# A decoder trunk with experts: weight tiles cut 4 blocks by 1024 columns instead of 8 by 512, down tiles with rows 4p + k, gate and up of two slabs at once

## The chip, the core and the metric

The kernel runs on one core of a Trainium2 chip. The metric is the device time of one execution in microseconds. Three runs of the kernel before took 1360.49 to 1362.25 us, their median is 1360.89.

## What is computed

Two residual layers on x of 256 tokens by 1024, all in float32. The first has a mixer (gated spatial MLP and dilated attention, from one projection by w_in_ab of 2816 columns) and a dense SwiGLU of width 2816. The second has a mixer (block-sparse attention and a short convolution) and eight SwiGLU experts of width 3584, of which each token takes two. The change lies in the experts, and in two places of the first layer.

```python
def swiglu(h, wg, wu, wd):
    return (jax.nn.silu(h @ wg) * (h @ wu)) @ wd

def moe_swiglu(h, router_w, wg, wu, wd):
    logits = jnp.einsum('bsd,de->bse', h, router_w, preferred_element_type=jnp.float32)
    top_val, top_idx = lax.top_k(logits, TOP_K)
    gates = jax.nn.softmax(top_val, axis=-1)
    gate = jnp.einsum('bske,bsk->bse', jax.nn.one_hot(top_idx, N_EXPERTS, dtype=jnp.float32), gates).astype(h.dtype)
    out = jnp.zeros_like(h)
    for e in range(N_EXPERTS):
        out = out + gate[..., e:e + 1] * swiglu(h, wg[e], wu[e], wd[e])
    return out
```

## The kernel before, in words

**Engines and order.** Each engine has its own program in `decoder_trunk`, written out by hand; they meet by semaphores alone. SP issues all loads of weights, TensorE (PE) multiplies, ScalarE (ACT) and VectorE (DVE) prepare operands and empty PSUM, POOL gathers token rows and adds results.

**The ring.** Every weight goes through `raw_ring`: RING = 7 slots of 2 MB (128 partitions by TILE = 4096 floats). The `slot_loaded` semaphores tell that a tile has landed. A tile is consumed in four units of 1024 floats per partition.

**The stages.** The first layer's mixer lasts to about 105 us, its dense FFN to 300, the second layer's mixer and router to 422. Then come the experts:
- *Job 0* (422 to 541 us): one expert for up to 128 tokens. To multiply with full precision, each unit is split: ACT writes `w_hi` (L457), DVE the remainder `w_lo` (L462), and TensorE makes six matmuls per unit (L876 and L877 with `w_hi`, L881 with `w_lo`). A job has 21 tiles, 84 units. Up to SPLITS = 4 units are split ahead.
- *The pair stage* (541 to 985 us): two pairs of experts, each expert with up to 64 tokens. Two tiles of two experts are multiplied side by side, unsplit, straight from the ring (L1534 gate and up, L1530 down); one *step* is such two tiles, 4.194 MB in four DMAs of half a tile (`pair_loads`, L636). A pair has 21 steps.
- *The last jobs* (985 to 1357 us): a loop of jobs like job 0 (`job_loads`, L604), three of which are executed here.

**The steps of a job or pair.** An expert's 3584 hidden columns are cut into SLABS = 7 slabs of SLAB = 512. The list `job_steps` orders the 21 tiles on all engines; a step is (kind, slab), with g for gate, u for up, d for down:

```python
job_steps = [("g", 0), ("u", 0), ("g", 1), ("u", 1)]
for i in range(2, SLABS):
    job_steps += [("g", i), ("u", i), ("d", i - 2)]
job_steps += [("d", SLABS - 2), ("d", SLABS - 1)]
```

`expert_tile` (L606) cuts the tile out of DRAM. A gate or up tile is 8 blocks of 128 rows by 512 columns, so a partition gets eight pieces of 2 KB from rows of 3584 floats. A down tile is 512 whole rows of 1024 floats: block k holds rows 128k + p, four pieces of 4 KB for partition p.

When gate of a slab is complete in PSUM, ACT writes its silu to `moe_silu` (L2073 in a pair, L2102 in a job), and DVE multiplies it with up into `moe_h` (`gate_times_up`, L2706, 128x512). Two slabs together are transposed by TensorE (`transpose_h`, L1495), and copied by ACT and DVE: `moe_hT_hi` and `moe_hT_lo` in a job (L2045, L2694), `moe_hT_full` in a pair. Blocks of 128 columns of `moe_h`, transposed, meet the down tile's blocks k. Behind the last gate step DVE also transposes the next job's gathered rows (L2668), and before the last down step it splits them (`xg_lo`, L2676). In job 0 DVE has the tables of the routing to make between its splits as well (`ranked`, `gates`, `job_map` and others; L2775 is a reduction of the last).

**In the first layer** the last two units of the V projection (`project(U_V4L + 1, first["out_ab"], 0, 5)`, L1451; four blocks of 128 input rows for two token tiles each) end on banks 2 and 3 of PSUM. In `attention` the first pair of scores goes to banks 0 and 1; the second goes to 2 and 3 and waits until ACT and DVE have copied V out of them (L1765, L2299). The scores of a pair are L1041, transposes of probabilities L1059.

**Addresses.** `act_hi`, `act_lo` and, 64 bytes lower, `ffn_in_hi` and `ffn_in_lo` start at R0 = place[0] + PHASE + 256 (L231). The dense FFN's first matmuls (L870 to L872) hold 128x128 of `ffn_in` as weights and stream 256 columns.

## Time and profile before

| | |
|---|---|
| median of 3 runs | 1360.89 us |
| profiled execution | 1363.64 us, span 1361.9 us |
| TensorE busy | 1220.5 us, 90% |
| VectorE busy | 753.6 us, 55% |
| ScalarE busy | 649.7 us, 48% |
| GpSimd busy | 93.0 us, 7% |
| DMA | 432.67 MB, mean 318 GB/s |
| span in tenths, pair stage | TensorE 6 to 7, VectorE 0, DMA 9 |
| span in tenths, last jobs | TensorE 9, VectorE 9, DMA 9 |

The profile is of one execution, whose own time stands beside its span; the 1.7 us between them lie around it. Shares are means over stages with different limits, so the stages are read one by one. In a wait, "X <- Y" says that X was idle until Y ended; "SPq" is a wait in SP's own queue. The row of a group gives busy time, mean of one instruction, and the idle time before it with what ended it.

### The profile page before, as it was taken

The numbers are of one execution on the slowest core, as the hardware profiler recorded it, in microseconds if no ns is written. First come the engines' busy times: TensorE is split into PE (matmuls) and PEld (weight loads), VectorE is DVE, ScalarE is ACT, GpSimd is POOL, SyncE is SP. The second block draws the span as 40 slices with busy tenths as digits, with TensorE's granted clock in tenths as the row PEclk, the third lists the DMA queues.
The fourth block names the chain that finished last, engine by engine and source line by source line (L and its number), as shares of the span: only waits on it lengthen the run. The fifth ranks groups of instructions, "written<-read, shape, count | busy, mean of one in ns | idle before, by whom it ended". The sixth has DMA issues, their size and how long they took to land.

```text
span 1361.9 us, 16728 instructions
## 1 busy us (share of the span) xinstructions
PE 1220.5 (90%) x6153; PEld 862.7 (63%) x6153; DVE 753.6 (55%) x1009; ACT 649.7 (48%) x828; POOL 93.0 (7%) x114
## 2 busy tenths in 40 slices
PE   9999999999999999976767677667789999999998
PEld 7888999988878788322222222222268888888886
DVE  6876555567969998000000000000079999999998
ACT  5676444446858777000000000000067787778776
POOL 1010000000140050200000200000020002001100
PEclk9999999999999999999999899999999999999999
DMA  9934543542766999999999999999999999999992
GB/s 344 367 139 172 186 155 124 190 159 101 256 233 236 351 373 329 324 394 394 393 393 407 364 385 394 395 395 395 403 366 393 396 380 380 394 397 367 390 399 96
DMA packets 186030, 432.67 MB, mean 318 GB/s; under 512 B 7084, under 2 KB 15040, under 8 KB 185968
## 3 DMA queue, kind: packets, MB, share of 16 engines
q1 hardware_dynamic: 182480, 422.82, 83.1%
q0 software_dynamic: 3488, 9.01, 2.8%
q8 instruction: 41, 0.67, 0.2%
q14 instruction: 21, 0.17, 0.0%
HBM read 424.63 MB, written 8.93 MB: 318 GB/s over the span
## 4 chain that ended last, share of the span: by engine, by line
PE 63%; SPq 30%; DMA 2%; issue 2%; DVE 2%; ACT 1%; DVEq 0%; ACTq 0%
SPq L636 28%; PE psum L881 14%; PE psum L877 13%; PE psum L876 13%; PE psum L870 6%; PE psum L872 5%; PE psum L871 5%; DMA raw_ring<-in_moe_w_gate 2%; SPq L604 2%; PE psum L1534 1%; PE psum L1495 1%; DMA x_residual<-in_x 1%; DVE w_lo L462 0%; PE psum L911 0%; PE psum L1073 0%
## 5 line engine op out<-in xcount | busy, mean ns | idle before, releaser
L462 DVE TENSOR_TENSOR w_lo<-raw_ring,w_hi 128x1024 fp32r<-128x1024 f32 x338 | 403.2, 1222 | 53.1 <-ACT w_hi L457 49.5
L457 ACT ACTIVATE w_hi<-raw_ring 128x1024 fp32r<-128x1024 f32 x339 | 355.3, 1060 | 117.3 <-PE psum L881 85.6
L1534 PE MATMUL psum<-raw_ring,xg_full 128*64 128x512 f32 x896 | 207.9, 607 | 82.4 <-DMA raw_ring<-in_moe_w_gate 46.1
L1534 PEld LDWEIGHTS psum<-raw_ring,xg_full 128*64 128x64 f32 x896 | 70.2, 139 | 215.7 <-issue 207.4
L444 DVE TENSOR_TENSOR w_lo<-raw_ring,w_hi 128x1024 fp32r<-128x1024 f32 x124 | 151.8, 1230 | 80.3 <-ACT w_hi L436 79.4
L2706 DVE TENSOR_TENSOR moe_h<-moe_silu,psum 128x512 f32<-128x512 f32 x42 | 28.7, 684 | 287.4 <-PE psum L1534 271.4
L876 PE MATMUL psum<-w_hi,xg_hi 128*128 128x512 f32 x448 | 178.6, 399 | 5.6 <-ACT w_hi L457 5.5
L436 ACT ACTIVATE w_hi<-raw_ring 128x1024 fp32r<-128x1024 f32 x124 | 130.9, 1059 | 103.4 <-PE psum L872 73.1
L877 PE MATMUL psum<-w_hi,xg_lo 128*128 128x512 f32 x448 | 177.0, 395 | 0.0
L2073 ACT ACTIVATE moe_silu<-psum 128x512 f32<-128x512 f32 x14 | 8.4, 597 | 343.4 <-PE psum L1534 343.4
L881 PE MATMUL psum<-w_lo,xg_hi 128*128 128x512 f32 x448 | 141.5, 397 | 1.3 <-DVE w_lo L462 1.2
L1530 PE MATMUL psum<-raw_ring,moe_hT_full 128*64 128x512 f32 x448 | 102.7, 597 | 40.1 <-DMA raw_ring<-in_moe_w_down 40.1
L1530 PEld LDWEIGHTS psum<-raw_ring,moe_hT_full 128*64 128x64 f32 x448 | 35.0, 136 | 106.4 <-issue 106.4
L876 PEld LDWEIGHTS psum<-w_hi,xg_hi 128*128 128x128 f32 x448 | 84.1, 188 | 27.3 <-issue 4.0
L881 PEld LDWEIGHTS psum<-w_lo,xg_hi 128*128 128x128 f32 x448 | 83.7, 188 | 23.5 <-DVE w_lo L462 3.7
L877 PEld LDWEIGHTS psum<-w_hi,xg_lo 128*128 128x128 f32 x448 | 84.3, 188 | 19.4
L876 PE MATMUL psum<-w_hi,moe_hT_hi 128*128 128x512 f32 x224 | 89.1, 398 | 0.0
L877 PE MATMUL psum<-w_hi,moe_hT_lo 128*128 128x512 f32 x224 | 88.5, 395 | 0.0
L870 PE MATMUL psum<-ffn_in_hi,w_hi 128*128 128x256 f32 x288 | 81.2, 282 | 0.0
L872 PE MATMUL psum<-ffn_in_hi,w_lo 128*128 128x256 f32 x288 | 80.9, 281 | 0.0
L871 PE MATMUL psum<-ffn_in_lo,w_hi 128*128 128x256 f32 x288 | 80.9, 281 | 0.0
L881 PE MATMUL psum<-w_lo,moe_hT_hi 128*128 128x512 f32 x224 | 70.6, 396 | 0.0
(346 smaller groups left out, 1567.4 us busy)
## 6 DMA issues: line engine op xcount, KB each, us to landing
raw_ring<-in_moe_w_gate SPq DMA_DIRECT2D x28, 2048.0 KB, 19.5
...
raw_ring<-in_moe_w_up SPq DMA_DIRECT2D x56, 1024.0 KB, 14.3
...
raw_ring<-in_ffn_w_gate SPq DMA_DIRECT2D x5, 2048.0 KB, 10.9
...
```

The costliest lines, as they stand in the source:

```text
L444: dve.tensor_tensor(part(wl, u, w), raw_unit(u), part(wh, u, w).bitcast(F32), ALU.subtract).then_inc(lo_ready, 1)
L457: act.activation(wh[:, v % SPLITS, :], moe_raw(i, q), ACT.Copy).then_inc(hi_ready, 1)
L462: dve.tensor_tensor(wl[:, v % SPLITS, :], moe_raw(i, q), wh[:, v % SPLITS, :].bitcast(F32), ALU.subtract).then_inc(lo_ready, 1)
L636: sp.dma_start(dst[:, ks, :], src[:, ks, :]).then_inc((pair_first_halves(j, v)[0], slot_loaded[slot])[half], 16)
L870: pe.matmul(out_, sh, mh_, start=start, stop=False)
L871: pe.matmul(out_, sh, ml_, start=False, stop=False)
L872: return pe.matmul(out_, sl, mh_, start=False, stop=stop)
L876: pe.matmul(out_, sh, mh_, start=start, stop=False)
L877: return pe.matmul(out_, sl, mh_, start=False, stop=False)
L881: return pe.matmul(out_, sh, ml_, start=False, stop=stop)
L1530: mm = pe.matmul(ps[rows, 6 + r, :], mh_full[:, i % 2, q, rows], weights, start=i == 0 and q == 0, stop=i == SLABS - 1 and q == 3)
L1534: mm = pe.matmul(ps[rows, b, :], xg_full[:, k, rows], weights, start=k == 0, stop=k == KD - 1)
```

## The change

**Groups of two slabs.** The 7 slabs become groups (0, 1), (2, 3), (4, 5) and (6). A gate or up step is now (kind, group, part): of a group of two slabs, part 0 holds the first four blocks of 128 rows, part 1 the last four, each with 1024 columns, so a partition gets four pieces of 4 KB. Slab 6 keeps eight pieces of 2 KB. The order is g, g, u, u of a group, then the two downs of the group before. A job still has 21 tiles of the same 2 MB.

**Down tiles.** `expert_tile` takes rows 4p + k for block k: a partition gets four adjacent rows, 16 KB in one piece in a job and 8 KB in each half tile of a pair. The columns of `moe_h` follow: DVE writes column 4f + c of a slab to place 128c + f.

**Once for a group.** silu and the product with up are made once for a group, over 128x2x512 and 128x2x128x4; waits on `silu_ready` and `h_ready` count groups (TURNS) instead of slabs. In job 0 the start waits for the parts of `xg_lo` in the new order, and the routing tables stand at other steps.

**Attention of the first layer.** The last V unit is cut in two: its blocks 0 and 1 before `attention`, 2 and 3 behind the second pair of scores, which now uses banks 5 and 7. The copies of V out of PSUM stand later: on ACT between the second and third exp, on DVE behind the first four maxima. ACT's `split_hi` of the output projection's fourth unit stands behind exp(7).

**Address.** R0 lies 32 bytes lower.

In the SP program of pair 1, from a gate step on, before (ISA rows move no data, waits among them):

```order
L636 DMA raw_ring<-in_moe_w_gate 128x4x512
L636 DMA raw_ring<-in_moe_w_up 128x4x512 x4
L636 DMA raw_ring<-in_moe_w_down 128x2x1024 x2
L636 ISA
L636 DMA raw_ring<-in_moe_w_down 128x2x1024
```

and the same engine and place with the change:

```order
L659 DMA raw_ring<-in_moe_w_gate 128x2x1024
L659 DMA raw_ring<-in_moe_w_up 128x2x1024 x8
L659 DMA raw_ring<-in_moe_w_down 128x2048 x2
L659 ISA
L659 DMA raw_ring<-in_moe_w_down 128x2048
```

Each step keeps its four DMAs of half a tile; two up steps now follow each other, and a half tile of down is one run of 2048 floats for each partition.

In the DVE loop of the last jobs, around the product of silu and up, before:

```order
L462 TENSOR_TENSOR w_lo<-raw_ring,w_hi 128x1024
L2699 ISA
L2706 TENSOR_TENSOR moe_h<-moe_silu,psum 128x512
L461 REGISTER_ALU
L462 TENSOR_TENSOR w_lo<-raw_ring,w_hi 128x1024
```

and with the change:

```order
L462 TENSOR_TENSOR w_lo<-raw_ring,w_hi 128x1024
L2738 ISA
L2746 TENSOR_TENSOR moe_h<-moe_silu,psum 128x2x128x4
L461 REGISTER_ALU
L462 TENSOR_TENSOR w_lo<-raw_ring,w_hi 128x1024
```

The product stays ahead of the last split of its up tile; there are four of them in a job instead of seven, three with twice the elements.

In the PE program of the first layer, the end of the V projection and the scores, before:

```order
L876 MATMUL psum<-w_hi,act_hi 128x256
L877 MATMUL psum<-w_hi,act_lo 128x256
L881 MATMUL psum<-w_lo,act_hi 128x256 x8
L1041 MATMUL psum<-kT,qT 128x128 x12
L1025 MATMUL psum<-p_uv,gmlp_wT 128x64 x8
L1041 MATMUL psum<-kT,qT 128x256 x6
```

and with the change:

```order
L904 MATMUL psum<-w_lo,act_hi 128x256 x4
L1081 MATMUL psum<-kT,qT 128x128 x12
L899 MATMUL psum<-w_hi,act_hi 128x256
L900 MATMUL psum<-w_hi,act_lo 128x256
...
L904 MATMUL psum<-w_lo,act_hi 128x256 x4
L1062 MATMUL psum<-p_uv,gmlp_wT 128x64 x8
L1081 MATMUL psum<-kT,qT 128x256 x6
```

Twelve of the unit's 24 matmuls now stand between the first two pairs of scores (L1081, twelve matmuls) and the spatial gating (L1062).

The diff, cut to its core:

```diff
-        R0 = place[0] + PHASE + 256
+        R0 = place[0] + PHASE + 224
...
-        job_steps = [("g", 0), ("u", 0), ("g", 1), ("u", 1)]
-        for i in range(2, SLABS):
-            job_steps += [("g", i), ("u", i), ("d", i - 2)]
-        job_steps += [("d", SLABS - 2), ("d", SLABS - 1)]
-        TURNS = (SLABS + 1) // 2
+        groups = [tuple(range(i, min(i + 2, SLABS))) for i in range(0, SLABS, 2)]
+        TURNS = len(groups)
+        job_steps = []
+        for g, slabs in enumerate(groups):
+            for kind in ("g", "u"):
+                job_steps += [(kind, g, part) for part in range(len(slabs))]
+            if g > 0:
+                job_steps += [("d", i, 0) for i in groups[g - 1]]
+        job_steps += [("d", i, 0) for i in groups[-1]]
+        turn_steps = {job_steps.index(("g", g + 1, 0)): g for g in range(TURNS - 1)}
+        LAST_TURN = job_steps.index(("d", SLABS - 2, 0))
+        LAST_GATE, LAST_UP = job_steps.index(("g", TURNS - 1, 0)), job_steps.index(("u", TURNS - 1, 0))
+
+        def projected(v, q, r):
+
+            kind, g, part = job_steps[v]
+            b = 0 if kind == "g" else 2
+            if len(groups[g]) == 2:
+                return b + r, 4 * part + q
+            return b, 2 * q + r
+
+        def group_complete(v):
+
+            kind, g, part = job_steps[v]
+            return kind != "d" and part == len(groups[g]) - 1
...
-        score_banks = [(0,), (1,), (2,), (3,), (0, 1), (2, 3), (0, 1), (2, 3)]
+        score_banks = [(0,), (1,), (5,), (7,), (0, 1), (2, 3), (0, 1), (2, 3)]
...
-            def expert_tile(e, kind, s, slot):
-
+            def expert_tile(e, v, slot):
+
+                kind, g, part = job_steps[v]
                 if kind == "d":
-                    src = moe_w_down[0, e, s * SLAB:(s + 1) * SLAB, :]
-                    dst = raw[:, slot, :].rearrange("p (k f) -> p k f", k=4)
+                    nrow, rows = 4, "(p k)"
+                    src = moe_w_down[0, e, g * SLAB:(g + 1) * SLAB, :]
                 else:
+                    n = len(groups[g])
+                    nrow, rows = KD // n, "(k p)"
                     w = moe_w_gate if kind == "g" else moe_w_up
-                    src = w[0, e, :, s * SLAB:(s + 1) * SLAB]
-                    dst = raw[:, slot, :].rearrange("p (k f) -> p k f", k=KD)
+                    c = groups[g][0] * SLAB
+                    src = w[0, e, part * nrow * P:(part + 1) * nrow * P, c:c + n * SLAB]
+                dst = raw[:, slot, :].rearrange("p (k f) -> p k f", k=nrow)
                 if len(src.shape) == 3:
-                    return dst, src.rearrange("o (k p) f -> p (o k) f", p=P)
-                return dst, src.rearrange("(k p) f -> p k f", p=P)
+                    return dst, src.rearrange(f"o {rows} f -> p (o k) f", p=P)
+                return dst, src.rearrange(f"{rows} f -> p k f", p=P)
...
+            def last_v_rows(first_row, end_row):
+
+                u = U_V4L + 1
+                _, r0, n, _, w = units[u]
+                parts = [(r, tt, slice(tt * P, tt * P + P)) for r in range(first_row, end_row) for tt in range(TT)]
+                pe.wait_ge(hi_ready, u + 1)
+                for r, tt, sl in parts:
+                    by_high(ps[:, 2 + tt, 0:w], act_hi[:, r0 + r, sl], act_lo[:, r0 + r, sl], part(wh, u, w)[:, r, :], False)
+                pe.wait_ge(lo_ready, u + 1)
+                for r, tt, sl in parts:
+                    mm = by_low(ps[:, 2 + tt, 0:w], act_hi[:, r0 + r, sl], part(wl, u, w)[:, r, :], r0 + r == KD - 1)
+                if end_row == n:
+                    mm.then_inc(unit_used, 1)
...
                     if p >= 2:
                         pe.wait_ge(max_ready, 2 * p)
+                    if p == 2:
+                        pe.wait_ge(proj_act, 6)
+                        pe.wait_ge(v_last, 1)
...
                 scores_pair(0)
-                pe.wait_ge(proj_act, 6)
-                pe.wait_ge(v_last, 1)
                 scores_pair(1)
+                last_v_rows(2, 4)
...
             heads_T(3, 6)
-            project(U_V4L + 1, first["out_ab"], 0, 5)
+            last_v_rows(0, 2)
...
+            def buffers_free(j, v):
+
+                kind, g, part = job_steps[v]
+                if g > 0 and part == 0 and kind != "d":
+                    pe.wait_ge(silu_ready if kind == "g" else h_ready, TURNS * j + g)
...
+                        if v < 2:
+                            k = projected(v, q, 0)[1]
+                            if m is None and k % 2 == 0:
+                                pe.wait_ge((first_pair_lo, xg_lo_ready)[k // 2 % 2], k // 4 + 1)
+                            elif m is not None and k % 4 == 0:
+                                pe.wait_ge(xg_lo_ready, 2 * s + (k // 4 + 1))
...
-                for n in range(4):
-                    exp(n)
+                exp(0)
+                exp(1)
+                act.wait_ge(unit_used, first["out_ab"])
+                act.activation(pv[:, 0, 512:QW], ps[:, 2, 0:QW - 512], ACT.Copy, scale=small[:, RS:RS + 1]).then_inc(proj_act, 1)
+                exp(2)
+                exp(3)
...
                 exp(7)
+                split_hi(act, first["out_ab"] + 3)
...
+            def gate_silu(j, g):
+
+                if g > 0:
+                    act.wait_ge(h_ready, TURNS * j + g)
+                n = len(groups[g])
+                act.activation(msg[:, 0:n, :], ps[:, 0:n, :], ACT.Silu).then_inc(silu_ready, 1)
...
                     maximum(n)
+                dve.wait_ge(unit_used, first["out_ab"])
+                dve.tensor_scalar(pv[:, 1, 512:QW], ps[:, 3, 0:QW - 512], small[:, RS + 1:RS + 2], None, ALU.mult).then_inc(v_last, 1)
                 inverse(0, 4)
...
-            def gate_times_up(j, v, i, s):
-
-                dve.wait_ge(silu_ready, SLABS * j + (i + 1))
+            def gate_times_up(j, v, g, s):
+
+                dve.wait_ge(silu_ready, TURNS * j + (g + 1))
                 if s is None:
                     dve.wait_ge(pair_step_used, pair_steps_before(j) + v + 1)
                 else:
                     dve.wait_ge(unit_used, s * JOB_UNITS + (U_MOE + 4 * v + 4))
-                if i >= 2:
-                    dve.wait_ge(hT_done, TURNS * j + i // 2)
-                dve.tensor_tensor(mh[:, i % 2, :], msg[:, i % 2, :], bank(2 + i % 2), ALU.mult).then_inc(h_ready, 1)
+                if g > 0:
+                    dve.wait_ge(hT_done, TURNS * j + g)
+                n = len(groups[g])
+                dve.tensor_tensor(mh[:, 0:n, :].rearrange("p n (c f) -> p n f c", c=4),
+                                  msg[:, 0:n, :].rearrange("p n (f c) -> p n f c", c=4),
+                                  ps[:, 2:2 + n, :].rearrange("p n (f c) -> p n f c", c=4), ALU.mult).then_inc(h_ready, 1)
...
+                        if kind == "u" and group_complete(v) and w == 4 * v + SPLITS + 3:
+                            gate_times_up(j, v, g, s)
```

## Rows read from the trace of the kernel before

**Rows 1.** Table of queues: the queue that SP feeds; packets, MB, share of 16 engines.
```profile
q1 hardware_dynamic: 182480, 422.82, 83.1%
```

**Rows 2.** Stretches: us, busy PE, PEld, DVE, ACT, POOL, clock, DMA share, GB/s.
```profile
500.00:520.00 20.00, 20.00 (x88) 16.09 (x87) 17.97 (x17) 15.40 (x16) 5.85 (x7) 1.00 0.82 313
600.00:700.00 100.00, 69.18 (x308) 24.34 (x306) 2.76 (x4) 2.39 (x4) 0.00 (x0) 1.00 1.04 394
1060.00:1080.00 20.00, 20.00 (x87) 16.13 (x86) 18.16 (x17) 15.47 (x16) 0.00 (x0) 1.00 1.04 393
```

**Rows 3.** Waits of PE (560:985: us, times, longest), the chain by line, waits of SP (985:1345).
```profile
PE psum L1534 <- DMA raw_ring<-in_moe_w_gate: 46.1, 24, 3.3
...
SPq L636 28%; PE psum L881 14%; PE psum L877 13%; PE psum L876 13%; PE psum L870 6%; PE psum L872 5%; PE psum L871 5%; DMA raw_ring<-in_moe_w_gate 2%; SPq L604 2%; PE psum L1534 1%; PE psum L1495 1%; DMA x_residual<-in_x 1%; DVE w_lo L462 0%; PE psum L911 0%; PE psum L1073 0%
...
SPq L604 <- DVE w_lo L462: 149.7, 22, 10.0
```

**Rows 4.** DMA views of 700:716, 719:747 and 30:36 us.
```profile
DMA packets 3119, 6.19 MB, mean 387 GB/s; under 512 B 95, under 2 KB 95, under 8 KB 3119
...
DMA packets 2976, 11.45 MB, mean 409 GB/s; under 512 B 174, under 2 KB 174, under 8 KB 2973
...
DMA packets 1184, 2.37 MB, mean 394 GB/s; under 512 B 20, under 2 KB 37, under 8 KB 1184
```

**Rows 5.** Timeline of SP: start, us, engine, line, operation, count.
```profile
552.11 2.27 SPq L636 DMA_DIRECT2D raw_ring<-in_moe_w_up  x4
```

**Rows 6.** Timeline of PE, last down tiles of the pair stage; in brackets idle before.
```profile
976.41 3.65 PE L1530 MATMUL psum<-raw_ring,moe_hT_full 128*64 128x512 f32 x16 [1.43 <-DMA raw_ring<-in_moe_w_down]
...
981.54 3.65 PE L1530 MATMUL psum<-raw_ring,moe_hT_full 128*64 128x512 f32 x16 [1.48 <-DMA raw_ring<-in_moe_w_down]
```

**Rows 7.** Timeline of ACT, the first and the seventh tile of the last jobs.
```profile
986.85 2.95 ACT L457 ACTIVATE w_hi<-raw_ring 128x1024 fp32r<-128x1024 f32 x3 [16.45 <-DMA raw_ring<-in_moe_w_gate]
...
1024.73 3.91 ACT L457 ACTIVATE w_hi<-raw_ring 128x1024 fp32r<-128x1024 f32 x4 [0.35 <-DMA raw_ring<-in_moe_w_down]
```

**Rows 8.** Timeline of DVE in the last jobs: two units, 1.40 us apart.
```profile
1066.88 1.23 DVE L462 TENSOR_TENSOR w_lo<-raw_ring,w_hi 128x1024 fp32r<-128x1024 f32 x1 [0.17 <-ACT w_hi L457]
1068.28 1.23 DVE L462 TENSOR_TENSOR w_lo<-raw_ring,w_hi 128x1024 fp32r<-128x1024 f32 x1 [0.17 <-ACT w_hi L457]
```

**Rows 9.** Groups of DVE, 985:1345: count, busy us, mean ns, idle before.
```profile
L462 DVE TENSOR_TENSOR w_lo<-raw_ring,w_hi 128x1024 fp32r<-128x1024 f32 x248 | 296.6, 1223 | 48.2 <-ACT w_hi L457 45.5
L2706 DVE TENSOR_TENSOR moe_h<-moe_silu,psum 128x512 f32<-128x512 f32 x21 | 14.3, 682 | 0.0
L2694 DVE TENSOR_TENSOR moe_hT_lo<-psum,moe_hT_hi 128x1024 fp32r<-128x1024 f32 x9 | 11.0, 1224 | 1.4 <-ACT moe_hT_hi L2045 1.4
L2668 DVE STREAM_TRANSPOSE xg_T<-xg_quarter_rows 128x512 f32<-128x512 f32 x6 | 3.9, 686 | 0.0
L2676 DVE TENSOR_TENSOR xg_lo<-xg_T,xg_hi 128x512 fp32r<-128x512 f32 x4 | 2.6, 685 | 0.0
```

**Rows 10.** Timelines of PE and DVE in job 0.
```profile
465.01 0.74 PE L881 MATMUL psum<-w_lo,xg_hi 128*128 128x512 f32 x2 [1.21 <-DVE w_lo L462]
...
463.05 0.26 DVE L2775 TENSOR_REDUCE routing<-routing 128x12 f32<-128x96 f32 x1
```

**Rows 11.** Timeline of PE: last V unit, scores of two pairs, third pair, transposes.
```profile
75.66 0.36 PE L876 MATMUL psum<-w_hi,act_hi 128*128 128x256 f32 x1
...
78.66 1.68 PE L1041 MATMUL psum<-kT,qT 64*128 64x128 f32 x24
...
82.55 1.57 PE L1041 MATMUL psum<-kT,qT 64*128 64x256 f32 x12 [0.28 <-DVE small L2351]
...
91.75 0.85 PE L1059 MATMUL psum<-const,probs 128*128 128x128 f32 x6 [0.99 <-ACT probs_T L1823]
```

**Rows 12.** Timeline of PE in the dense FFN, two of 29 rows in a run.
```profile
236.73 0.28 PE L870 MATMUL psum<-ffn_in_hi,w_hi 128*128 128x256 f32 x1
...
240.05 0.28 PE L871 MATMUL psum<-ffn_in_lo,w_hi 128*128 128x256 f32 x1
```

225 lines of the change are left out of this document (98 added, 127 removed).

## Prediction

> **What bounds the kernel now.** I read the table of queues first: with 423 MB, the queue that SP feeds holds the 16 DMA engines for 83% of the span [rows 1]. The table by stretches then splits the run [rows 2]. While job 0 runs (500 to 520 us) TensorE is busy throughout and DMA is not. In the pair stage (600 to 700) it is the reverse: TensorE is busy for 69 us of 100, DMA all the time. In the last jobs (1060 to 1080) both are busy, so the table cannot tell, and the waits must. In the pair stage TensorE's idle time ends with a landing of weights, 46.1 us of it with gate tiles, and the chain of waits runs for 28% of the span through SP's issues at L636, which stall because the DMA queue is full [rows 3]. In the last jobs SP itself waits 149.7 us for VectorE to free a ring slot: there TensorE sets the pace, DMA follows. So bytes per microsecond count in the pair stage, and almost nowhere else.
>
> The pair stage also shows that the rate is not one number. In a stretch that moves only gate and up tiles (700 to 716) it is 387 GB/s, in one that moves only down tiles (719 to 747) 409 GB/s [rows 4]. The first come in pieces of 2 KB (6.19 MB in 3119 packets, 95 of them small), the second in 4 KB (11.45 MB in 2976, 174 small): 512 against 1024 float32 columns. Another tensor with 2 KB pieces, w_in_ab at 30 to 36 us, runs at 394, though its rows have 2816 columns and not 3584. The rate follows the piece's length, not the tensor.
>
> **The change, part by part.**
>
> 1. *Longer pieces in the pair stage.* Three steps of pair 1 are issued before TensorE frees slots; the fourth waits for its first pair step and goes out at 552.11 [rows 5]. From there the stage is DMA's. 39 steps of 4.194 MB remain, 25 of gate and up and 14 of down: 104.9/387 + 58.7/409 = 271.0 + 143.6 = 414.6 us. The stretch to the last landing near 981.5 [rows 6] is 429 us; the other 15 are POOL's gathers and sums, which do not change. Afterwards 21 of the 25 come in 4 KB pieces; the four steps of slab 6 stay at 2 KB. I price 4 KB at 409, the row of the same length: 88.1/409 + 16.8/387 = 215.4 + 43.4 = 258.8 us, **12.2 less**. Down comes in 8 KB, which no row shows. Per engine a 2 KB piece takes 2048·16/387 = 84.7 ns and a 4 KB piece 160.2 ns, so 75.5 ns for 2 KB and 9.2 fixed; 8 KB then takes 311.2 ns, 421 GB/s: 58.7/421 = 139.5 us, **4.1 less**. Its bounds are 409 (a gain of 0) and the rate without the fixed part, 434 (a gain of 8.3). The number of issues stays 4 for each step. TensorE is not in the way: a step of 32 matmuls needs two pieces of 3.65 us, 7.3 us, where DMA needs 10.3 [rows 6].
>
> The 9.2 ns are an intercept from two lengths. The Trainium skill, page "DMA: Bandwidth & Descriptors", section "Why small descriptors are slow (HBM only)", puts the fixed part at about 3 cycles of the bus for each packet, of 32 bytes a cycle: 67 cycles for 2 KB and 131 for 4 KB. By that I estimate 396 for the longer gate and up pieces and 414 for down, and the stage would gain 6.9 us instead of 16.3. The rows disagree with it, since 387 and 409 differ by 5.7% and the rule has 2.3%; I go by the rows.
>
> 2. *Hand-over to the last jobs.* The first tile of the last jobs starts ScalarE at 986.85, and it waits for a landing before each of the next five tiles, until 1024.73 [rows 7]. These 38 us hold about 34 of TensorE's own time: 6 tiles of 4 units of 1.40 us [rows 8]. With loads 5% quicker 2 us go; bounds 0 and 4. **2.0 less.** Later jobs: nothing, DMA is ahead there [rows 3].
>
> 3. *moe_h for two slabs at once, written in permuted order* (128x2x128x4, each element 128 words from the last). Now one slab takes 682 ns, 7 in a job [rows 9]. In the pair stage VectorE has nearly nothing else to do (2.8 us of 100 [rows 2]), so any price is hidden there. In job 0 and the last jobs it is nearly full: 84·1.223 + 7·0.682 + 3.5·1.224 + 2·0.686 + 2·0.685 = 114.5 us of a job's 84·1.40 and some 2.3 for transposes (L1495 has 1% of the chain, 13.6 us, in six jobs [rows 3]), 119.9. No row has such a write. The lower bound is the row of a contiguous 128x1024 from PSUM, moe_hT_lo, 1.22 us. For the upper I take the dearest element in a row of some length: the reduction over 96 elements at 0.26 us, 2.7 ns each [rows 10], 2.8 us for 1024. At 2.8 a job costs 3·2.8 + 1.4 - 4.8 = 5.0 us more on VectorE, just within the 5.4 of room. And at the place itself: when the last up unit ends, three units are split ahead, so the next w_lo must be there 3·1.40 + 0.93 = 5.1 us later (a unit's last two of six matmuls read it); behind moe_h queues one w_lo of 1.23 and two hand-overs of 0.17 [rows 8], which leaves 3.5 us. Both bounds fit. **0.**
>
> The Trainium skill, page "Vector Engine (DVE) Microarchitecture Reference", section "Measured stream behaviour on trn2", speaks against this write: a destination that hops at every element cost 1.71 to 2.51 ns a column there. By it I estimate 1.8 to 2.7 us for two slabs, which the 3.5 us still hold; the sum would stay.
>
> 4. *Job 0.* TensorE waits 1.21 us for one w_lo at 465.01, when VectorE has the job map in front of it [rows 10]. The slab before it is multiplied earlier now, which takes 0.68 off that place, and the dearer write before it gives up to 1.4 back. **0**, bounds -1.2 and +1.4.
>
> 5. *Attention of layer 0.* Half of the last V unit moves behind the second pair of scores, so the scores and VectorE's maxima begin up to 1.5 us earlier (the unit holds TensorE from 75.66 to 78.66); the copies of V now lie inside the chains of VectorE and ScalarE. TensorE's work stays the same, and of its idle time there the two larger waits are 0.28 and 0.99 us [rows 11]; more than these 1.3 is not to be had. **0.8 less**, bounds 0 and 1.3.
>
> 6. *The region of activations 32 bytes lower.* It moves what TensorE reads in the dense FFN. 28 matmuls there from 236.73 to 240.05 make 118.6 ns each, single steps 0.11 to 0.13 [rows 12]. If the mean of the 864 moved by 3.5 ns either way, that is 3.0 us. **0**, bounds -3 and +3.
>
> Sum: 12.2 + 4.1 + 2.0 + 0.8 = 19.1 us less. The profiled execution took 1363.64 us, 2.75 above the median of the runs shown, 1360.89; 1363.6 - 19.1 = 1344.5, and against the median **1342 us**.
>
> **Rivals.**
> - *Pieces over 4 KB go no faster* (they are cut, or a 4 KB piece is already at the limit). Nothing longer is in a row of SP's queue. 4.1 is lost: 1346.
> - *Only part of the 22 GB/s is the length*, the rest the source: down rows are whole and adjacent, gate rows are cut out of 14,336 bytes. With two fifths of each gap (387 to 396, 409 to 414): 222.5 + 43.4 + 141.8 = 407.7, 6.9 less, hand-over 1, attention 0.8: 1352. Against it stands w_in_ab with 394 at other rows [rows 4]. The rule of the Trainium skill's page "DMA: Bandwidth & Descriptors", above, would end here.
> - *None of it is the length.* Gate and up keep 387, down 409: 1360. The same 394 speaks against it, for it only that both lengths come from different tensors.
> - *Slower: the permuted write makes VectorE the bound of job 0 and the last jobs.* The place is moe_h in front of w_lo; it decides from 3.5 us for two slabs. To eat the gain, four jobs must lose 19.1, 4.8 each beyond the 5.4 of room: 10.2 over 3.5 two-slab writes, 2.9 above the 1.37 of now, so 4.3 us. At 5 us a job costs 12.7 - 5.4 = 7.3 more, 29 in four: 1371. For it: VectorE has 5% of room. Against it: a transposing 128x512 writes as fast as a plain one, 686 ns [rows 9].
>
> **How the numbers follow.** The forecast has 0.62, pieces over 4 KB without effect 0.15, part of the gap 0.09, none 0.05, VectorE 0.05; 0.04 stay for a wait that I do not see, half of it slower. The likeliest time is 1342. Downward the bounds are 4.2 for down, 2 hand-over, 1.2 job 0, 0.5 attention, 3 FFN, 10.9 in all; some two thirds of it, 7, gives 1335. Upward the range reaches to the partial case with a little of the FFN's bound: 1354. Outside are the last three cases and the extremes, less than 2 in 10. A measurement of this kernel tells about 0.2%, 2.7 us. Faster by more: the first three cases, and part of the rest, 0.88. Within: no effect of length, 0.06. Slower: 0.06.
>
> **What would show it.** Right: in the pair stage the rate is about 409 where gate and up move and about 421 where down moves, the last landing comes some 16 us earlier after the same start, and TensorE still waits for landings there. The last jobs keep 1.40 us a unit, and moe_h takes 1.2 to 2.8 us without a wait for w_lo behind it. Wrong: a rate of gate and up tiles below 400; SP waiting for pair steps inside the pair stage; TensorE idle before w_lo in the last jobs; other steps than 118.6 ns in the dense FFN.

## The result, and the profile after

The changed kernel took 1329.95 us (median of four runs, 1328.52 to 1331.77), against 1360.89 before: a ratio of 0.977, 95% interval 0.9755 to 0.9789. That is 30.9 us less, where 18.9 less were forecast, and it lies below the forecast range of 1335 to 1354. The profiled execution took 1331.16 us, its span is 1329.4.

To see where the time went, the run is cut at seven matmuls on the timeline of TensorE: the first of `row_src`, of the p_qk transposes, of the dense FFN (`w_hi`, `ffn_in_hi`), of the x_residual transposes behind the FFN, of job 0 (`w_hi`, `xg_hi`), of the pair stage (`xg_full`), of the last jobs, and of `moe_y_hi` at the end. Each column is the distance of two such starts in the profiled execution of that kernel, in us. The experiments, told below, stand in the same table.

| kernel | opening | projection | attention | dense FFN | layer 2 | job 0 | pair stage | last jobs | median |
|---|---|---|---|---|---|---|---|---|---|
| before | 23.9 | 46.3 | 39.2 | 185.3 | 127.4 | 122.8 | 443.2 | 367.2 | 1360.89 |
| changed | 20.6 | 45.1 | 38.6 | 179.2 | 125.9 | 128.8 | 426.1 | 358.4 | 1329.95 |
| e1, before, new address | 20.9 | 45.1 | 39.1 | 179.2 | 125.9 | 120.7 | 442.9 | 360.0 | 1341.39 |
| e2, changed, old address | 20.9 | 46.3 | 38.7 | 185.3 | 127.3 | 128.3 | 426.0 | 367.2 | 1349.06 |
| e3, tables later | 20.9 | 45.1 | 38.6 | 179.2 | 125.9 | 132.8 | 425.9 | 358.5 | 1335.37 |
| e4, jobs with plain rows | 21.1 | 45.1 | 38.6 | 179.2 | 125.9 | 122.4 | 426.0 | 357.7 | 1324.43 |
| e5, down in 4 KB everywhere | 21.0 | 45.1 | 38.6 | 179.2 | 125.9 | 122.9 | 430.2 | 357.6 | 1328.73 |
| e6, before, down rows 4p + k | 21.2 | 46.3 | 39.1 | 185.3 | 127.4 | 125.1 | 438.8 | 367.3 | 1359.63 |
| e9, 4 KB, permuted write | 20.6 | 45.1 | 38.6 | 179.2 | 125.9 | 127.4 | 426.1 | 358.5 | 1329.27 |
| e10, 16 KB, plain write | 20.9 | 45.1 | 38.6 | 179.2 | 125.9 | 127.4 | 426.1 | 357.7 | 1329.24 |
| f1, e4 at + 160 | 21.0 | 45.5 | 38.6 | 184.4 | 125.9 | 121.9 | 426.1 | 360.4 | 1332.32 |
| f2, e4 at + 192 | 21.6 | 46.4 | 38.7 | 186.1 | 127.4 | 123.1 | 426.2 | 366.5 | 1344.36 |
| f3, e4 at + 128 | 21.2 | 46.3 | 38.8 | 186.8 | 127.6 | 123.2 | 426.1 | 366.5 | 1344.87 |
| e12, e4 and a wait | 20.9 | 45.1 | 38.6 | 179.2 | 125.9 | 122.3 | 426.0 | 357.6 | 1323.64 |

(f1 to f3: one run each. Where an expectation counts the FFN or the pair stage to its own last matmul, it is about 5 us more, or 3.1 to 3.5 less, than here.) The opening of the profiled execution of before is an outlier: the same code takes 20.6 to 21.6 in every other row, about the 2.75 us by which that execution stood above its median. Of the rest, 17.1 us went in the pair stage, where the forecast looked; about 18 in projection, attention, FFN, layer 2 and last jobs, where it had seen 2.8; and job 0 became 6.0 longer.

**The pair stage** went as forecast. Of the page after, the queue that SP feeds, and the chain by line:

```profile
q1 hardware_dynamic: 115408, 422.82, 81.3%
...
SPq L659 15%; PE psum L904 12%; PE psum L899 12%; PE psum L900 12%; DMA raw_ring<-in_moe_w_down 6%; PE psum L893 6%; PE psum L895 5%; PE psum L894 5%; DMA raw_ring<-in_moe_w_up 4%; PE psum L1573 3%; DVE w_lo L462 2%; DMA raw_ring<-in_moe_w_gate 2%; SPq L623 1%; PE psum L1569 1%; PE psum L1533 1%
```

The same 423 MB take 115,408 packets instead of 182,480 [rows 1], and SP's stalled issues, now L659, are 15% of the chain instead of 28% [rows 3]; landings of weights take the place of some. The DMA view of three stretches of the changed kernel (640:660, 667:681 and 686:702 us):

```profile
DMA packets 2128, 8.19 MB, mean 410 GB/s; under 512 B 128, under 2 KB 128, under 8 KB 2128
...
DMA packets 809, 5.88 MB, mean 420 GB/s; under 512 B 92, under 2 KB 92, under 8 KB 92
...
DMA packets 3114, 6.19 MB, mean 387 GB/s; under 512 B 91, under 2 KB 91, under 8 KB 3114
```

The first moves gate and up in 4 KB pieces: 410 GB/s, where [rows 4] had 387 for 2 KB. The second moves down tiles in 8 KB (of 809 packets only 92 are under 8 KB): 420, where 4 KB had 409. The third is slab 6, still 2 KB: 387. By the packet rule of the Trainium skill's page "DMA: Bandwidth & Descriptors", section "Why small descriptors are slow (HBM only)", the first two were estimated at 396 and 414. The trace disagrees with 410 and 420, so the measurement decides. TensorE still ends its waits there with landings (view of waits, 538:964, us, times, longest):

```profile
PE psum L1569 <- DMA raw_ring<-in_moe_w_down: 35.9, 28, 1.8
PE psum L1573 <- DMA raw_ring<-in_moe_w_up: 35.2, 23, 2.4
PE psum L1573 <- DMA raw_ring<-in_moe_w_gate: 33.8, 23, 3.8
```

**TensorE's own pace** is what the forecast had not seen. ScalarE's timeline in the last jobs of the changed kernel, two units:

```profile
1152.93 1.06 ACT L457 ACTIVATE w_hi<-raw_ring 128x1024 fp32r<-128x1024 f32 x1 [0.29 <-PE psum L904]
1154.29 1.06 ACT L457 ACTIVATE w_hi<-raw_ring 128x1024 fp32r<-128x1024 f32 x1 [0.30 <-PE psum L904]
```

Each waits for TensorE to free a buffer, and they come 1.36 us apart, where [rows 8] had 1.40. In the dense FFN, TensorE's timeline:

```profile
227.99 0.28 PE L893 MATMUL psum<-ffn_in_hi,w_hi 128*128 128x256 f32 x1
...
230.71 0.28 PE L893 MATMUL psum<-ffn_in_hi,w_hi 128*128 128x256 f32 x1
```

24 matmuls lie between these two, 2.72 us: 113.3 ns each, where [rows 12] had 118.6.

**Job 0** has a stall that was not there. VectorE's and TensorE's timelines of the changed kernel:

```profile
489.25 0.28 DVE L2860 TENSOR_SCALAR slot_quarters<-routing,const 128x44 int32<-128x44 f32 x1 [5.05 <-DMA routing<-slot_table]
...
489.92 5.76 DVE L462 TENSOR_TENSOR w_lo<-raw_ring,w_hi 128x1024 fp32r<-128x1024 f32 x5
```

```profile
491.19 1.22 PE L904 MATMUL psum<-w_lo,xg_hi 128*128 128x512 f32 x2 [3.00 <-DVE w_lo L462]
492.21 0.63 PE L899 MATMUL psum<-w_hi,xg_hi 128*128 128x512 f32 x1
```

VectorE waits 5.05 us for the slot tables to be loaded (their loads are issued by GpSimd, L821 and L824), the splits behind it come late, and TensorE stands for 3.00 us. Stretches around it (columns as in [rows 2]):

```profile
484.00:486.00 2.00, 2.00 (x11) 1.65 (x10) 0.20 (x1) 1.79 (x3) 0.00 (x0) 1.00 1.01 392
...
492.00:494.00 2.00, 2.00 (x6) 1.52 (x6) 2.00 (x3) 1.06 (x1) 2.00 (x1) 0.50 0.43 180
494.00:496.00 2.00, 2.00 (x6) 1.57 (x5) 1.67 (x2) 0.99 (x1) 1.97 (x3) 0.50 0.52 115
498.00:500.00 2.00, 2.00 (x10) 1.66 (x9) 1.41 (x2) 1.62 (x2) 1.39 (x3) 1.00 1.10 459
```

The granted clock, 1.00 before, is 0.50 from 492 to 496 (1.2 instead of 2.4 GHz), and the matmuls of 0.39 us take 0.63; at 498 it is back. The 14 matmuls from 491.19 to 497.30 take 6.1 us; at the 0.23 us from one to the next just before the stall (487.12 to 487.80) they would take 3.2. TensorE's waits for `w_lo` in all of job 0 (405:545: us, times, longest), of the changed kernel and of e1, which is the kernel before at the new address:

```profile
PE psum L904 <- DVE w_lo L462: 6.1, 5, 3.0
```

```profile
PE psum L881 <- DVE w_lo L462: 1.3, 1, 1.3
```

The 4.8 us of further waiting and the 2.9 of low clock are 7.7 of the 8.1 us by which job 0 is longer than in e1.

### The profile page after: what moved, and what is told of

It is laid out like the page before. It is cut to its first block, busy times and chain, and to the rows that moved or that the text cites. A ratio compares the mean times of both kernels' runs of the same rounds, so it can differ in the third digit from the quotient of the medians.

```text
span 1329.4 us, 16619 instructions
## 1 busy us (share of the span) xinstructions
PE 1203.7 (91%) x6153; PEld 860.0 (65%) x6153; DVE 761.4 (57%) x991; ACT 649.1 (49%) x810; POOL 102.3 (8%) x114
## 3 DMA queue, kind: packets, MB, share of 16 engines
q1 hardware_dynamic: 115408, 422.82, 81.3%
## 4 chain that ended last, share of the span: by engine, by line
PE 61%; SPq 17%; DMA 14%; DVE 4%; issue 2%; ACT 1%; POOL 0%; DVEq 0%; ACTq 0%; POOLq 0%
SPq L659 15%; PE psum L904 12%; PE psum L899 12%; PE psum L900 12%; DMA raw_ring<-in_moe_w_down 6%; PE psum L893 6%; PE psum L895 5%; PE psum L894 5%; DMA raw_ring<-in_moe_w_up 4%; PE psum L1573 3%; DVE w_lo L462 2%; DMA raw_ring<-in_moe_w_gate 2%; SPq L623 1%; PE psum L1569 1%; PE psum L1533 1%
## 5 line engine op out<-in xcount | busy, mean ns | idle before, releaser
L462 DVE TENSOR_TENSOR w_lo<-raw_ring,w_hi 128x1024 fp32r<-128x1024 f32 x338 | 397.3, 1221 | 41.9 <-ACT w_hi L457 31.6
L444 DVE TENSOR_TENSOR w_lo<-raw_ring,w_hi 128x1024 fp32r<-128x1024 f32 x124 | 151.7, 1231 | 70.6 <-ACT w_hi L436 69.7
L2746 DVE TENSOR_TENSOR moe_h<-moe_silu,psum 128x1024 f32<-128x1024 f32 (+1 forms) x24 | 42.4, 1768 | 239.6 <-PE psum L1573 223.4
L2118 ACT ACTIVATE moe_hT_full<-psum 128x512 f32<-128x512 f32 x8 | 4.8, 597 | 206.8 <-PE psum L1533 206.8
L2107 ACT ACTIVATE moe_silu<-psum 128x1024 f32<-128x1024 f32 (+1 forms) x24 | 21.8, 907 | 171.1 <-PE psum L1573 171.1
L2884 DVE COPY moe_hT_full<-psum 128x512 f32<-128x512 f32 x6 | 4.2, 692 | 138.1 <-PE psum L1533 138.1
## 6 DMA issues: line engine op xcount, KB each, us to landing
raw_ring<-in_moe_w_gate SPq DMA_DIRECT2D x28, 2048.0 KB, 21.2
raw_ring<-in_moe_w_up SPq DMA_DIRECT2D x56, 1024.0 KB, 18.5
```

The source lines that it names most:

```text
L444: dve.tensor_tensor(part(wl, u, w), raw_unit(u), part(wh, u, w).bitcast(F32), ALU.subtract).then_inc(lo_ready, 1)
L462: dve.tensor_tensor(wl[:, v % SPLITS, :], moe_raw(i, q), wh[:, v % SPLITS, :].bitcast(F32), ALU.subtract).then_inc(lo_ready, 1)
```

## Experiments

**e1 and e2: the address alone.** e1 is the kernel before with the first line below, e2 the changed kernel with the second.

```diff
-        R0 = place[0] + PHASE + 256
+        R0 = place[0] + PHASE + 224
...
-        R0 = place[0] + PHASE + 224
+        R0 = place[0] + PHASE + 256
```

> The kernel before with R0 32 bytes lower and nothing else. Theory A (the address alone makes TensorE's fp32r matmuls quicker): the unit of six matmuls falls from 1.400 to 1.360 us, 336 units of it 13.4 us, the dense FFN from 190.2 to 184.0 us, the projections of both mixers by some 3 us: about 1339 us. Theory B (in the jobs it is the new order of steps, which lets neighbouring matmuls write different banks, or the longer pieces that land beside them; the address helps only where nothing else changed): FFN and projections as above, but the unit stays at 1.400: about 1352 us. Theory C (the chip or the run, not the kernel): 1361 us.

> The changed kernel with R0 back at + 256. Theory A: everything but the address stays, so the unit goes back to 1.400 us, the FFN to 190 us, and the time to about 1330 + 22 = 1352 us. Theory B: the unit stays at 1.360 us and only FFN and projections go back: about 1339 us. In both the pair stage keeps its 423 us from its first matmul to its last.

Measured: e1 1341.39 us (ratio to before 0.9855, 0.984 to 0.987), e2 1349.06 (0.9914, 0.9901 to 0.9928). ScalarE's timeline in the last jobs, first of e1, then of e2:

```profile
1150.64 1.07 ACT L457 ACTIVATE w_hi<-raw_ring 128x1024 fp32r<-128x1024 f32 x1 [0.30 <-PE psum L881]
1152.00 1.06 ACT L457 ACTIVATE w_hi<-raw_ring 128x1024 fp32r<-128x1024 f32 x1 [0.29 <-PE psum L881]
```

```profile
1150.97 1.07 ACT L457 ACTIVATE w_hi<-raw_ring 128x1024 fp32r<-128x1024 f32 x1 [0.34 <-PE psum L904]
1152.37 1.06 ACT L457 ACTIVATE w_hi<-raw_ring 128x1024 fp32r<-128x1024 f32 x1 [0.33 <-PE psum L904]
```

1.36 us in e1, 1.40 in e2. The unit follows the address in both kernels, with and without the rest of the change, so theory A stands and B falls. By the table e1 gains 1.2 us in the projection, 6.1 in the FFN, 1.5 in layer 2, 2.1 in job 0 and 7.2 in the last jobs, with small change some 18.5; its pair stage stays at 443. e2 keeps the 426.0 of the pair stage. The two halves of the change hardly touch each other, and the address is the larger.

**e3: is it the wait for the tables?** In job 0, VectorE takes the tables up two steps later.

```diff
-                        if v == 11:
+                        if v == 13:
                             tables()
```

> The changed kernel with VectorE's reading of the slot tables in job 0 moved from behind step 11 to behind step 13. Theory D (job 0 is longer by 6 us because VectorE waits 5.05 us there for the tables' DMA, which holds up w_lo and then lets the granted clock fall to 0.50 for some 6 us): the wait is gone, no stretch below 1.00 in job 0, and the time falls by 3 to 6 us to 1324 to 1327. Theory E (job 0 is longer because of the dearer product of silu and up, 2.04 instead of 0.68 us twice, and the wait is only where it shows): no more than 1 us is gained, 1329.

Measured: 1335.37 us, 5.4 above the changed kernel, job 0 132.8. Neither theory: the wait moved down the chain. VectorE's view of waits in job 0 of e3, and GpSimd's timeline:

```profile
DVE xg_T L2707 <- DMA xg_quarter_rows<-x_quarter_rows,slot_row: 8.8, 1, 8.8
```

```profile
497.73 11.32 POOL L848 COPY routing<-routing 128x1 f32<-128x1 f32 x1 [16.38 <-DVE routing L2865]
```

GpSimd copies one column of the tables before it can gather the rows of pair 1. That copy now took 11.32 us, the gathers went out 14 us later, and VectorE waited 8.8 us for the rows. The chain from VectorE's tables over GpSimd and DMA back to VectorE has no room to lose.

**e4: plain rows in the jobs.** Pairs stay as changed; jobs get the old down rows and a plain product.

```diff
-                    nrow, rows = 4, "(p k)"
+                    nrow, rows = 4, "(k p)" if single else "(p k)"
...
+                if s is not None:
+                    dve.tensor_tensor(mh[:, 0:n, :], msg[:, 0:n, :], ps[:, 2:2 + n, :], ALU.mult).then_inc(h_ready, 1)
+                    return
```

> The changed kernel, but in jobs the down tiles keep rows k 128 + p (four pieces of 4 KB) and the product of silu and up is written plainly; pairs stay as changed. If the permuted write costs time where VectorE is full (theory E): the product falls from 2.04 to 1.2 to 1.4 us, the waits for w_lo of 0.7 to 0.9 us in job 0 go, and 2 to 4 us are gained: 1326 to 1328. If it is hidden (the prediction's step 3): the loops of the last jobs stay at 117.2 us each, 1330 within 1 us.

Measured: 1324.43 us (ratio to before 0.9728, 0.9715 to 0.9741), job 0 122.4, last jobs 357.7. VectorE's groups in the last jobs, of the changed kernel and of e4 (count, busy us, mean ns, idle before):

```profile
L462 DVE TENSOR_TENSOR w_lo<-raw_ring,w_hi 128x1024 fp32r<-128x1024 f32 x247 | 290.7, 1220 | 37.8 <-ACT w_hi L457 28.9
L2746 DVE TENSOR_TENSOR moe_h<-moe_silu,psum 128x1024 f32<-128x1024 f32 x9 | 18.4, 2040 | 0.0
L2746 DVE TENSOR_TENSOR moe_h<-moe_silu,psum 128x512 f32<-128x512 f32 x3 | 3.3, 1093 | 0.0
```

```profile
L2747 DVE TENSOR_TENSOR moe_h<-moe_silu,psum 128x1024 f32<-128x1024 f32 x9 | 10.9, 1214 | 0.0
L2747 DVE TENSOR_TENSOR moe_h<-moe_silu,psum 128x512 f32<-128x512 f32 x3 | 2.0, 680 | 0.0
```

The time is below what either theory said. The permuted write costs 2.04 us for two slabs, the plain one 1.21. In the last jobs nine of them made a difference of 0.7 us in all; in job 0 something made 6.4. e4 changes two things in the jobs, the write and the pieces, so the next two runs take them apart.

**e9 and e10: which half of e4?** Each does all the work, but the columns of `moe_h` do not match the down rows, so neither output is the reference's. e9 has e4's first line only, e10 its second part only.

> As e4, pieces of 4 KB in the jobs' down tiles, but with the product written in the permuted order of the change; the down rows no longer match the order, so the jobs' output is not the reference's, all work is done. Theory F (16 KB pieces make the tables' DMA late): no wait of VectorE for the tables over 2 us, job 0 at 122.4 + 1 to 3 us for the dearer write, 1325 to 1327 us. Theory E (the dearer write makes job 0 late): job 0 near 128.8, 1330 us.

> The changed kernel, pieces of 16 KB in the jobs' down tiles, with the product written plainly in jobs; the columns of moe_h no longer match the down rows, so the jobs' output is not the reference's, all work is done. Theory F: VectorE still waits 4 us or more for the tables, job 0 is 126 to 128.8, 1328 to 1330 us. Theory E: job 0 near 122.4, 1324 to 1325 us.

Measured: 1329.27 us (four runs, 1326.10 to 1329.93) and 1329.24 (1327.84 to 1330.89), job 0 127.4 in both. Each half alone costs 5.0 us there, both together 6.4. They do it by different ways. DMA issues of the tables' loads, in this order: before, changed, e4, e10 (count, KB, median us to landing):

```profile
routing<-slot_table POOLq DMA_DIRECT2D x5, 11.0 KB, 5.3
```

```profile
routing<-slot_table POOLq DMA_DIRECT2D x5, 11.0 KB, 6.7
```

```profile
routing<-slot_table POOLq DMA_DIRECT2D x5, 11.0 KB, 5.5
```

```profile
routing<-slot_table POOLq DMA_DIRECT2D x5, 11.0 KB, 7.0
```

With 16 KB pieces in the down tiles the tables land after 6.7 and 7.0 us instead of 5.3 and 5.5 (e9, with 4 KB, has 5.4), as theory F had it. The median of five loads hides the last of them. GpSimd's first load of the tables, in the changed kernel and in e4, and VectorE's step behind the last in e4 (in the changed kernel it is the one at 489.25, above):

```profile
478.13 0.59 POOL L821 DMA_DIRECT2D routing<-slot_table  x1 [5.34 <-DMA slot_table<-routing,table_row]
```

```profile
477.03 0.59 POOL L821 DMA_DIRECT2D routing<-slot_table  x1 [5.29 <-DMA slot_table<-routing,table_row]
```

```profile
484.71 0.29 DVE L2863 TENSOR_SCALAR slot_quarters<-routing,const 128x44 int32<-128x44 f32 x1 [1.60 <-DMA routing<-slot_table]
```

From the first load's issue to VectorE's going on are 11.1 us in the changed kernel and 11.4 in e10, against 7.7 in e4 and 7.6 in e9. VectorE's waits in job 0 of e10, then of e9:

```profile
DVE slot_quarters L2863 <- DMA routing<-slot_table: 5.3, 1, 5.3
```

```profile
DVE xg_T L2707 <- DMA xg_quarter_rows<-x_quarter_rows,slot_row: 3.3, 1, 3.3
DVE slot_quarters L2860 <- DMA routing<-slot_table: 2.1, 1, 2.1
```

e10 waits 5.3 us for the tables; e9 waits 2.1 for them and 3.3 for the gathered rows. GpSimd's timeline in e9:

```profile
497.47 11.52 POOL L831 DMA_INDIRECT xg_quarter_rows<-x_quarter_rows,slot_row  x1 [0.31 <-issue]
```

One gather took 11.52 us to issue; the other three there take 1.0 to 1.1. Behind the late rows TensorE stands for 2.2 us up to 519.05, and the granted clock is 0.50 from 522 to 524. The write also costs TensorE directly, as `w_lo` comes late behind it: from 430 to 466 its waits for `w_lo` are 3.2 us in e9 and 3.1 in the changed kernel, but 1.4 in e4 and 1.5 in e10. So F and E both hold, and neither alone: e10 came out as F had it, e9 near what E had. In the changed kernel VectorE waits for the tables and for no rows; there the late tables cost 5.0 (e4 to e10), and the write adds 1.4 (e10 to the changed kernel).

**e12: why GpSimd is slow there.** e4, and VectorE waits after the tables until GpSimd has copied them.

```diff
                 dve.tensor_copy(r(T_STOK, 2 * JCOLS).rearrange("p (c j) -> p c j", c=2), held).then_inc(tables_ready, 1)
+                dve.wait_ge(slot_row_ready, 1)
```

> As e4, and behind the slot tables in job 0 VectorE also waits until GpSimd has made its three small copies of them. Theory K (a GpSimd instruction that meets an unbroken run of w_lo on VectorE does not end before the run does: the copy of one column took 7.92 us in e4 and ended within 0.2 us of the run's end, 5.65 in the changed kernel, 11.32 in e3): the copies take 0.2 us each, the gathers start 6 us or more earlier, VectorE's wait of 2.0 us for the gathered rows goes, for about 1 us of waiting at the tables: job 0 between 121 and 122.5 us, 1323 to 1325. Theory L (the long copy is GpSimd's own, or a flaw of the trace): VectorE now waits out the 7.9 us, w_lo comes late, TensorE stands still for 5 us or more, and job 0 is 127 us or more, 1329 or more.

GpSimd in the changed kernel, whose run of w_lo from 489.92 to 495.68 stands above:

```profile
490.07 5.65 POOL L848 COPY routing<-routing 128x1 f32<-128x1 f32 x1 [9.04 <-DVE routing L2865]
```

It ends at 495.72. VectorE and GpSimd in e4:

```profile
485.38 8.03 DVE L462 TENSOR_TENSOR w_lo<-raw_ring,w_hi 128x1024 fp32r<-128x1024 f32 x7
493.33 1.21 DVE L2747 TENSOR_TENSOR moe_h<-moe_silu,psum 128x1024 f32<-128x1024 f32 x1
```

```profile
485.54 7.92 POOL L848 COPY routing<-routing 128x1 f32<-128x1 f32 x1 [5.62 <-DVE routing L2868]
...
494.62 9.99 POOL L831 DMA_INDIRECT xg_quarter_rows<-x_quarter_rows,slot_row  x1 [0.91 <-POOL slot_row L850]
```

The copy of one column begins with a run of seven w_lo and ends at 493.46, when VectorE has gone on to the product, which reads PSUM (493.33); the next gather, 9.99 us, lasts nearly as long as the next run. GpSimd in e12:

```profile
486.11 0.18 POOL L848 COPY routing<-routing 128x1 f32<-128x1 f32 x1 [6.07 <-DVE routing L2868]
...
487.45 1.32 POOL L831 DMA_INDIRECT xg_quarter_rows<-x_quarter_rows,slot_row  x1 [0.91 <-POOL slot_row L850]
```

The copy takes 0.18 us, the gathers start 7 us earlier, VectorE's wait for the rows is gone, and VectorE's own wait for GpSimd is 0.5 us: theory K's outcome, and not L's. Job 0 gains only 0.1; VectorE's wait for the tables is 2.3 us here and 1.6 in e4. K's wording goes too far in two points. In e1 the copy ends at 492.45, before its run of `w_lo` does (GpSimd, then VectorE):

```profile
484.53 7.92 POOL L825 COPY routing<-routing 128x1 f32<-128x1 f32 x1 [5.63 <-DVE routing L2823]
```

```profile
484.37 9.33 DVE L462 TENSOR_TENSOR w_lo<-raw_ring,w_hi 128x1024 fp32r<-128x1024 f32 x8
```

And the three later gathers of e12 start inside VectorE's run of seven `w_lo` (486.57 to 494.61) and take 1.9 to 2.0 us each, so not every GpSimd instruction is held; what decides it stays open. The hold-up is also older than the change: the copy took 3.38 us in the kernel before and 7.92 in e1, whose job 0 is the shortest of all. The median of 1323.64 (1323.35 to 1325.37) can't be told from e4's 1324.43 (1323.23 to 1325.26).

**e5 and e6: the two lengths apart.** e5 is the changed kernel with old down rows and a plain product everywhere (the first two pieces), e6 the kernel before with new down rows (p k) and the permuted product (the last).

```diff
-                    nrow, rows = 4, "(p k)"
+                    nrow, rows = 4, "(k p)"
...
+                dve.tensor_tensor(mh[:, 0:n, :], msg[:, 0:n, :], ps[:, 2:2 + n, :], ALU.mult).then_inc(h_ready, 1)
...
-                dve.tensor_tensor(mh[:, i % 2, :], msg[:, i % 2, :], bank(2 + i % 2), ALU.mult).then_inc(h_ready, 1)
+                dve.tensor_tensor(mh[:, i % 2, :].rearrange("p (c f) -> p f c", c=4),
+                                  msg[:, i % 2, :].rearrange("p (f c) -> p f c", c=4),
+                                  bank(2 + i % 2).rearrange("p (f c) -> p f c", c=4), ALU.mult).then_inc(h_ready, 1)
```

> The changed kernel with rows k 128 + p for the down tiles everywhere (pieces of 4 KB in pairs and jobs) and the plain product; gate and up keep their 4 KB. Beside e4 only the pairs' down tiles differ, 8 KB there and 4 KB here. If 8 KB is worth what step 1 of the prediction says (409 to 421 GB/s): the pair stage is 4.1 us longer than 422.9, about 427, and the time about 1328.5 us. If pieces over 4 KB go no faster: 422.9 and 1324.5 us. If the whole fixed part goes (434 GB/s): 431 and 1332.5.

> The kernel before with down rows 4p + k alone (8 KB in pairs, 16 KB in jobs) and the permuted product for each slab; gate and up keep 2 KB, order, address and attention as before. By the prediction's rates the pair stage falls by 4.1 us, from 439.7 to 435.6; if pieces over 4 KB go no faster it stays at 439.7. In job 0 the theory of the 16 KB pieces (the tables' small packets each wait behind one) expects a wait of some us for the tables and 122.8 + 3 to 6 us; the theory of the dearer write expects a product of about 1.1 us for each slab instead of 0.68, and no wait for the tables.

Measured: pair stage 430.2 in e5 and 438.8 in e6, where both lengths old give 443.2 and both new 426.0. So 8 KB in down is worth 4.2 and 4.4 us, as step 1 priced it, and 4 KB in gate and up 13.0 and 12.8. The two figures for 4 KB hold the new order as well, and the 13.0 also the address (0.3 in e1). By the rates alone, 410 against the 387 of slab 6, the estimate for the 88.1 MB is 12.8, which leaves next to nothing for the order. e6 as a whole is 1359.63 us, a ratio of 1.0017 (0.9996 to 1.0038) with the runs of before beside it: job 0 gives back 2.3 of the 4.4, as VectorE waits 2.6 us for the tables there (none before) and the product takes 1.10 us a slab instead of 0.68. Six of its ten runs took 1358.45 to 1359.95 us and four 1367.53 to 1368.11; the trace is of one of the six, so what the four lost is not known.

**f1 to f3: other addresses.** e4 with R0 at + 160, + 192, + 128.

> As e4, with R0 64 bytes lower still (+ 160). In the runs so far act, xg and moe_hT start at 32 bytes past a multiple of 128 with the old address (unit 1.400 us) and at 0 with the new one (1.360); ffn_in at 96 (FFN 190.2 us) and at 64 (184.0); w_hi and w_lo always at 0. Theory G (multiples of 64 bytes are quick, whichever): here 64 and 0, so unit 1.360, FFN 184.0, 1324.5 us. Theory H (the place within 128 bytes against the split weights' counts, another one for 512 and for 256 columns): FFN with ffn_in at 0 goes to about 190, as the 256-column matmuls on act_hi got slower, 117 to 120 ns, when act_hi moved to 0; the unit is 1.40 us or more: 1345 us or more.

> As e4, with R0 32 bytes lower still (+ 192): act, xg and moe_hT at 96 past a multiple of 128, ffn_in at 32. Theory G: odd multiples of 32 bytes are slow, unit 1.400 us, FFN 190, 1342 us. Theory H: FFN at 32 near 117 ns a matmul, some 187 to 190 us, the unit at 1.38 to 1.42 us.

> As e4, with R0 at + 128, which is 128 bytes below the old address. Theories G and H: the same as the old address, unit 1.400 us, FFN 190.2 us, about 1343 us. If the pattern is longer than 128 bytes, something else.

Measured: last jobs 360.4, 366.5 and 366.5 us, FFN 184.4, 186.1 and 186.8, against 357.7 and 179.2 at + 224. Units of the last jobs come 1.37, 1.40 and 1.40 us apart, against 1.36. Theory G falls with f1, whose FFN is 5.2 slower; H had f1's FFN right, but its last jobs lose 2.7 and not the 10 of 252 units at 1.40. + 128 comes near + 256 in the last jobs, not quite in the FFN (186.8 and 185.3). Of the five places tried, + 224 is the best; which rule makes it so stays open.

## Why the prediction was wrong

| step | forecast | measured | from |
|---|---|---|---|
| 1 gate and up 2 to 4 KB | -12.2 | -13.0 | before to e5, pair stage |
| 1 down 4 to 8 KB | -4.1 | -4.2 | e5 to e4, pair stage |
| 2 hand-over | -2.0 | -1.6 (step 3's +0.7 is in it) and 0 | last jobs, e1 to changed and before to e2 |
| 3 permuted product | 0 | +0.7 and +1.4 | last jobs, e4 to changed; job 0, e10 to changed |
| 4 job 0 | 0 (-1.2 to +1.4) | +8.1 (step 3's +1.4 is in it) | e1 to changed |
| 5 attention | -0.8 | -0.4 or -0.5 | e1 to changed, before to e2 |
| 6 address | 0 (-3 to +3) | -18.5 | before to e1 |

**The mechanism that was argued is there, at its size.** The rates of 409 and 421 GB/s came out as 410 and 420, the stage gained 17.1 us (16.3 forecast), of which e1 shows 0.3 for the address alone, and TensorE still waits for landings. None of the rivals on the length holds.

**Step 6 failed, and by itself put the time outside the range.** The prediction priced the region's move for the dense FFN alone and took 3.5 ns either way as its bound. The FFN's matmuls moved by 5.3 ns, from 118.6 to 113.3. Worse, the region also holds `act_hi`, `xg_hi` and `moe_hT_hi`, the 128x128 operands that TensorE holds in the projections and jobs, and those matmuls sped up as well: 336 units by 0.04 us are 13.4 us of TensorE's time in the four jobs, of which e1's table row shows 9.3. (In the 864 matmuls of [rows 12] it is the weights that TensorE holds, and the 256 columns of `ffn_in` that it streams: `three` gets `part(wh, u, P)` ahead of `ffn_hi`. The description of the kernel before has these two the other way round.) The statement that the last jobs "keep 1.40 us a unit" is the same miss. The stretch of [rows 12] had held a hint: matmuls of equal size start 0.11 to 0.13 us apart there, 0.11 to 0.12 with the change, so more than their size set the pace. Which operand's place it is stays open, as every run moved the whole region. e2, the change without the move, took 1349.06 us, inside the forecast range. That step 4 missed the other way, so that the time is off by 12 us and not by more, is luck.

**Step 4 failed the other way.** It looked at `job_map` and at the product, in VectorE's program alone, and left out the loop that leaves it: tables by VectorE, loads and gathers by GpSimd over a queue of small packets, back to VectorE. Before, that loop closed with little to spare (e1 waits 0.5 us there). The 16 KB pieces delay the tables' loads; that is 5.0 of the 8.1 us. The write of step 3 is 1.4. The other 1.7 lie between e1 and e4, in the rest of the change (order, product for two slabs), and no run takes them apart. What followed TensorE's 3 us of standing, the low clock, was not priced at all.

**Step 3 had the price, but its 0 failed.** The write takes 2.04 us for two slabs, within 1.2 to 2.8. The Trainium skill, page "Vector Engine (DVE) Microarchitecture Reference", section "Measured stream behaviour on trn2", gave 1.71 to 2.51 ns a column; 2.04 us for 1024 is 1.99, so the trace agrees. But the 3.5 us of lead that were to hide it were not there everywhere. TensorE's timeline of the changed kernel, behind two products of job 0 (to 436.16 and 462.28) and behind the first of the last jobs (to 995.08):

```profile
437.27 0.73 PE L904 MATMUL psum<-w_lo,xg_hi 128*128 128x512 f32 x2 [0.76 <-DVE w_lo L462]
...
463.38 0.74 PE L904 MATMUL psum<-w_lo,moe_hT_hi 128*128 128x512 f32 x2 [0.91 <-DVE w_lo L462]
...
996.19 0.73 PE L904 MATMUL psum<-w_lo,xg_hi 128*128 128x512 f32 x2 [0.91 <-DVE w_lo L462]
```

e10 and e4, with the plain write, have none at the first two places and 0.16 us at the third. In job 0 VectorE has the routing's small steps between its splits; ahead of the product at 993.04 it had itself waited 2.89 us for `w_hi`. In the rest of the last jobs no `w_lo` is late. TensorE idle before `w_lo` in the last jobs, and other steps in the FFN than 118.6 ns, are two of the prediction's own signs of being wrong. The rival on VectorE had the right engine, but its price of 3.5 us and more did not come.

**Step 5** found half of its gain. TensorE's waits in the attention of the changed kernel:

```profile
80.38 0.52 PE L1099 MATMUL psum<-const,probs 128*128 128x128 f32 x3 [0.34 <-ACT probs_T L1857]
...
86.87 0.85 PE L1099 MATMUL psum<-const,probs 128*128 128x128 f32 x6 [0.99 <-ACT probs_T L1857]
```

The wait of 0.28 us ahead of the third pair of scores is gone; the one of 0.99 [rows 11] is unchanged. **Step 2** came near its 2 us at either address, but kept it only at the new one: ScalarE begins the seventh tile 36.7 us behind the start of the last jobs in before and in e1, and 35.1 in the changed kernel and in e2; the second of the three jobs begins after 121.6 us in before and 121.7 in e2, so there the gain was lost on the way, by what no run shows.

The steps add up to 29 to 30 us, the stages of the table without the opening to 29.3; the medians differ by 30.9. Of the difference, 1.2 is what the profiled execution of the changed kernel stands above its median.
